# Expert weights of a streaming-encoder layer loaded as 2 MB runs of two ring slots

## The diff under test

Two neighbouring slots are loaded by one transfer, so each partition gets 16 KB in one run, from a source that is laid out so on the host (`expert_units` puts the two units of a partition behind one another; this is outside the device's time). There are 192 transfers of 2 MB in place of 384 of 1 MB. A transfer waits until both of its slots are free, adds to the semaphore of the even slot, and TensorE waits on that semaphore for either unit. The order of the work, the ring and the dense and gate loads stay as they are.

```diff
@@ moe_source, load_moe, load_pass
-            return a["moe"][pair, u].rearrange("i p (k f) -> (i p) k f", k=4)
+            return a["moe"][pair, u // TWO].rearrange("i p f -> (i p) f")
...
-                sp.dma_start(as_rows(slot, 4), moe_source(i, u)).then_inc(arrived[slot], 16)
+                sp.dma_start(ring[:, slot:slot + TWO, :].rearrange("p u f -> p (u f)"), moe_source(i, u))\
+                  .then_inc(arrived[slot], 16)
...
-                    for u in range(RING, PAIR_UNITS + RING):
+                    for u in range(RING, PAIR_UNITS + RING, TWO):
-                        sp.wait_ge(s["unit"], CREDIT + PAIR_UNITS * (before + i) + (u - RING + 1))
+                        sp.wait_ge(s["unit"], CREDIT + PAIR_UNITS * (before + i) + (u - RING + TWO))
@@ the first twelve units
-            for u in range(RING):
+            for u in range(0, RING, TWO):
                 if u < DENSE_RING:
-                    i = max(j for j in range(len(dense_units)) if j % DENSE_RING == u)
+                    i = max(j for j in range(len(dense_units)) if j % DENSE_RING in (u, u + 1))
                     sp.wait_ge(s_dense, dense_used(i))
                 else:
                     sp.wait_ge(s_dense, DENSE_END)
@@ experts (TensorE)
-                    pe.wait_ge(arrived[slot], 16 * (2 * i + (u // RING + 1)))
+                    pe.wait_ge(arrived[slot - slot % TWO], 16 * (2 * i + (u // RING + 1)))
@@ expert_units (host)
-    return units
+    return np.ascontiguousarray(units.reshape(PAIRS, PAIR_UNITS // TWO, TWO, P, ROW).transpose(0, 1, 3, 2, 4))\
+        .reshape(PAIRS, PAIR_UNITS // TWO, P, TWO * ROW)
```

More of the change, by code:

```diff
@@ L55 @@
 PAIR_UNITS = 24
+TWO = 2
 LAGS = 3 * P
@@ L333, in load_pass @@
                             load_moe(i + 1, u - PAIR_UNITS, arrived)
-                for u in range(RING, PAIR_UNITS):
-                    sp.wait_ge(s["unit"], CREDIT + PAIR_UNITS * (before + PAIRS - 1) + (u - RING + 1))
+                for u in range(RING, PAIR_UNITS, TWO):
+                    sp.wait_ge(s["unit"], CREDIT + PAIR_UNITS * (before + PAIRS - 1) + (u - RING + TWO))
                     load_moe(PAIRS - 1, u, arrived)
```

## What the kernel has to compute

```python
# 256 tokens, D_MODEL 2048, 32 experts with a hidden width of 512
for e in range(N_EXPERTS):
    hid = jax.nn.silu(t @ w1[e]) * (t @ w3[e])
    out = out + combine[:, e:e + 1] * (hid @ w2[e])
```

## Baseline

| | |
|---|---|
| time, median of 3 runs | 1586.71 us (1583.26 to 1586.95) |
| the profiled execution: time, span | 1586.93 us, 1585.2 us |
| PE (TensorE) busy | 1538.2 us (97%) |
| DVE (VectorE), ACT (ScalarE) busy | 303.9 us, 192.2 us |
| moved by DMA | 498.86 MB in 73057 packets |
| loads of expert weights | 384 of 1024 KB, median 19.1 us from issue to landing |
| chain that ended last | PE 84%, DMA 13% (loads of expert weights 10%) |

### Its profile

The page is one execution under the profiler, slowest core; times in us unless marked ns, Lnnn a source line. Parts: engine busy times, 40 slices in busy tenths (PEclk is TensorE's granted clock), DMA queues, the critical chain, the costliest instruction groups (busy, mean ns, idle before and its releaser), DMA issues.

```text
span 1585.2 us, 20817 instructions
## 1 busy us (share of the span) xinstructions
PE 1538.2 (97%) x8498; PEld 897.5 (57%) x8498; DVE 303.9 (19%) x582; ACT 192.2 (12%) x355; POOL 16.1 (1%) x29
## 2 busy tenths in 40 slices
PE   7999999999999999999999999999999999997998
PEld 3344588886445745655655655655655655652443
DVE  0005244106303111112112012012012012011011
ACT  1101111100004011011011011011011011010200
POOL 0001100000000000000000000000000000000000
PEclk9999999999999999999999999999999999999999
DMA  9723633654434899999999999999999999999500
GB/s 321 293 82 119 192 120 120 199 177 161 159 133 186 338 422 422 422 422 422 422 423 422 422 422 422 421 422 422 422 422 422 422 422 422 422 420 421 233 27 26
DMA packets 73057, 498.86 MB, mean 315 GB/s; under 512 B 8520, under 2 KB 8680, under 8 KB 17216
## 3 DMA queue, kind: packets, MB, share of 16 engines
q1 hardware_dynamic: 71136, 492.86, 77.3%
q0 software_dynamic: 976, 2.63, 0.9%
q10 hardware_dynamic: 912, 2.90, 0.5%
HBM read 494.68 MB, written 3.67 MB: 314 GB/s over the span
## 4 chain that ended last, share of the span: by engine, by line
PE 84%; DMA 13%; issue 1%; DVE 1%; ACT 0%; SPq 0%; ACTq 0%
PE ps L1258 19%; PE ps L1279 14%; PE ps L1105 10%; DMA ring<-in_moe 10%; PE ps L1092 8%; PE ps L1240 8%; PE ps L1222 7%; PE ps L1145 7%; PE ps L1319 7%; DMA ring<-in_w_in 3%; PE ps L1015 1%; PE ps L968 1%; ACT work L574 0%; PE ps L1031 0%; PE ps L1207 0%
## 5 line engine op out<-in xcount | busy, mean ns | idle before, releaser
L1258 PE MATMUL ps<-ring,xT 128*64 128x256 f32 x4096 | 449.1, 380 | 7.2 <-DMA ring<-in_moe 7.0
L1258 PEld LDWEIGHTS ps<-ring,xT 128*64 128x64 f32 x4096 | 291.3, 137 | 160.3 <-DMA ring<-in_moe 14.4
L1279 PE MATMUL ps<-ring,work 128*64 128x512 f32 x1024 | 230.5, 596 | 15.7 <-ACT work L574 12.4
L1092 PE MATMUL ps<-ring,xT 128*128 128x512 f32 x384 | 171.5, 608 | 4.6 <-DMA ring<-in_w_in 3.6
L1105 PE MATMUL ps<-xT,ring 128*128 128x256 f32 x768 | 171.7, 379 | 0.0
L1279 PEld LDWEIGHTS ps<-ring,work 128*64 128x64 f32 x1024 | 76.1, 137 | 155.9 <-issue 140.4
L1105 PEld LDWEIGHTS ps<-xT,ring 128*128 128x128 f32 x768 | 143.1, 190 | 18.6
L914 DVE TENSOR_TENSOR h<-ps,h 128x512 f32<-128x512 f32 x128 | 88.5, 692 | 282.6 <-PE ps L1240 282.6
L1092 PEld LDWEIGHTS ps<-ring,xT 128*128 128x128 f32 x384 | 74.3, 195 | 98.1 <-issue 93.7
L1240 PE MATMUL ps<-bias,work 128*128 128x512 f32 x256 | 122.7, 612 | 0.0
L1222 PEld LDWEIGHTS ps<-work,xn 128*128 128x128 f32 x1024 | 115.6, 192 | 6.2 <-issue 6.2
(11 more groups left out here) (174 smaller groups left out, 500.9 us busy)
## 6 DMA issues: line engine op xcount, KB each, us to landing
ring<-in_moe SPq DMA_DIRECT2D x384, 1024.0 KB, 19.1
ring<-in_w_in SPq DMA_DIRECT2D x32, 768.0 KB, 4.4
ring<-in_w_in SPq DMA_DIRECT2D x16, 1024.0 KB, 28.9
ring<-in_wo SPq DMA_DIRECT2D x16, 1024.0 KB, 4.8
ring<-in_gate SPq DMA_DIRECT2D x16, 1024.0 KB, 23.5
ring<-in_w_in SPq DMA_DIRECT2D x16, 512.0 KB, 3.8
xT<-in_xT SPq DMA_DIRECT2D x4, 512.0 KB, 9.2
h<-in_x SPq DMA_DIRECT2D x2, 1024.0 KB, 45.0
```

Of the source, the lines that this page charges most:

```text
L1092: m = nc.tensor.matmul(ps[:, b, :], xT[:, k, t * P:(t + 1) * P], w[:, n * 512:(n + 1) * 512], start=(k == 0), stop=(k == KT - 1))
L1258: m = nc.tensor.matmul(ps[SLOTS * half:SLOTS * (half + 1), 2 + 2 * e + w, 0:SUB], xg[:, k, SLOTS * e:SLOTS * (e + 1)], rows[:, kk, SUB * h ...
L1279: m = nc.tensor.matmul(ps[SLOTS * e:SLOTS * (e + 1), 4 + c, :], hidT[:, e, k % 2, SLOTS * (k // 2):SLOTS * (k // 2 + 1)], rows[e][:, k, :] ...
```

## A guess before measuring

The prediction took DMA transfers to bound the expert stage. Refills 1.7 us later, less 4.6 us from a higher rate, summed to -2.9 us, giving 1584 us with a range of 1573 to 1590 us.

## On the chip

Run time went down by 0.84%.

The kernel takes 1571.4 us (median of 4 runs, 1570.83 to 1572.94) against 1585.99 us for the kernel before, run beside it: 14.6 us less. The ratio of the two is 0.9916 (95% interval 0.99 to 0.9932), which by itself would be 13.3 us (10.8 to 15.9); it is not the ratio of the medians. The profiled execution took 1571.87 us, with a span of 1570.1 us against 1585.2 us.

What follows compares the result with a forecast made beforehand.

Steps and rivals of the forecast that it cites:

- DMA sets the pace of the expert stage: Expert stage: DMA engines never idle from 540 us, 422 GB/s, 59.6 us a pair of experts against TensorE's 58.3 us.
- the refills begin 1.7 us later: Full ring: DMA waits for two free slots, not one, so the 372 refills and what hangs on them come 1.7 us later.
- the coarser waits cost little else: Late pairs: last starved step needs both units anyway, DMA keeps over a unit in hand at pair start; little further cost.
- fewer packets or transfers raise the rate by 0.5%: Expert refills, 924 us: less fixed cost per packet or transfer lifts 422 to 424 GB/s, an estimated gain of 4.6 us.
- TensorE's own pace bounds the gain at some 13 us: Expert stage: 16 unstarved pairs of 58.3 us would end it some 13 us earlier; even 430 GB/s gives no more.
- The strongest way to the other side: Expert loads: 422 GB/s is the path's limit, 16 KB rows drain less evenly, rate falls 0.5%, time 1593 us.

## Review

### Why the prediction was right and wrong

The main cause: a transfer's row (one partition's run of bytes) adds 9.4 ns to the time of the DMA engine that moves it, on top of its bytes; the change halved the rows of the expert weights, and the stage in which they arrive was paced by DMA (loads landed 59.6 us apart for each pair of experts, and TensorE needs 58.3 us). With transfers of 2 MB in rows of 4, 8 and 16 KB the rate in the stage was 410, 422 and 428.5 GB/s, and the kernel took 1614.99, 1586.95 and 1571.4 us.

The gain in four steps, each as the time from the first matmul of the first expert pair to the landing of the last load that TensorE waits for, read from one trace of each kernel:

| kernel | that time, us | step, us |
|---|---|---|
| before: 1 MB transfers, 8 KB rows, wait for one slot | 921.08 | |
| wait for two slots, both transfers still of 1 MB | 922.84 | +1.76 |
| the two made one transfer of 2 MB, still 8 KB rows | 922.28 | -0.56 |
| rows of 16 KB: the changed kernel | 908.42 | -13.86 |

That is 12.66 us of the 14.6 us by which the medians differ. Nothing shows the rest to be an effect of the change: in the two traces 2.0 us lay ahead of the experts, in unchanged code, 1.05 us of them in the first wait for weights, and for part of that stretch the granted clock was lower in the trace of before (0.94 against 0.99 from 60 to 80 us). In later sets the kernel before took 1583.35 us (19 runs) and 1583.04 us (7 runs), 12 us over the 1571.4 us.

- Forecast: DMA sets the pace of the expert stage (59.6 us a pair against TensorE's 58.3 us). Right. Its loads landed 59.6 to 59.7 us apart in the late pairs of the kernel before, and the time followed the rate in every variant.
- Forecast: the refills begin 1.7 us later, and all that hangs on them. Right. With the waits alone changed the load landed 1.76 us later, and the kernel took 1.0017 times as long (1.0006 to 1.0027).
- Forecast: the coarser waits cost little else, and DMA keeps over a unit in hand. Right as to the cost. With the waits alone changed the DMA share was 1.01 and the rate 422 GB/s all through the stage. TensorE did meet its loads earlier, from the sixth pair on and not the ninth, without moving the end. No pair began with a wait: in the late ones TensorE first used 14 units in 24.4 us, while DMA at 2.485 us a unit lands 9.8, so by this estimate some 4 were in hand at the start.
- Forecast: fewer packets or transfers raise the rate by 0.5%, to 424 GB/s, worth 4.6 us. This is the step that failed. The rate rose by 1.5%, to 428.5 GB/s, worth 13.9 us, and the packets (rows) did it, not the transfers. The term had the right sign and a third of its size, and so the sum was -2.9 us in place of 1.7 - 13.9 = -12.2 us, where the stage measured -12.66 us. The prediction had no row on a fixed cost and said so, chose a small number, and left open whether it is paid by packet or by transfer; the rows that it had from the kernel before could not give it, as its expert loads all had one size of row.
- Forecast: TensorE's own pace bounds the gain at some 13 us. Right, and the change comes close to it: 15 pairs at 58.32 us each, then one wait of 0.83 us. But the range ended at 1573 us, about where that bound lies below the median of before (1586.7 - 13 = 1573.7); it left no room for the spread of the kernel before itself, whose medians were 1583.04 to 1586.71 us from set to set, and 1571.4 us fell outside.
- The strongest way to the other side, 422 GB/s as a limit of the path, did not come about: rows of 16 KB passed it.

That next to nothing was won by fewer transfers is shown in both directions. 2 MB transfers in 8 KB rows stayed at 422 GB/s and took 1.0019 times the time before (1.0008 to 1.003). 1 MB transfers in 16 KB rows, of 64 even or 64 odd partitions, ran at 429 GB/s and took 0.9933 times (0.9916 to 0.9949). What 184 more transfers cost up to the last awaited load was 0.56 us in one comparison and 1.46 us in the other, 3 and 8 ns each; differences so small are not settled by one trace each.

The traces show that the cost of a row is the same over three sizes (4, 8 and 16 KB). They do not show what it consists of, nor whether it is spent on the side that reads, on the side that writes or in the engine between them: in these runs both sides had rows of one size, and no run took that apart.

### What to carry to other kernels

Where the DMA engines are busy all of the time and an engine waits for their loads, count the rows (one partition's contiguous bytes) on each engine, not the transfers: here time per MB was 2.410 us and 9.4 ns for each of 4, 8 or 16 rows. Then compare with the next engine's own pace, which bounds what can be won: here 59.6 us against 58.3 us a pair. At 428.5 GB/s a pair still takes DMA 58.7 us (24 x 2.447), a little more than TensorE, but the twelve units in store carry TensorE to the last pair; so still longer rows could give back no more than the 0.83 us that it waits there. Coarser transfers are paid for at the start of a full ring, where the first refill waits for two slots: 1.7 us.

### What the hardware showed beyond the question

Half the partitions can mean half the rate, with the DMA engines shown as busy. Rows of 16 KB in transfers to partitions 0 to 63 and 64 to 127 in turn moved 212 GB/s, and the kernel took 2498.73 us; the same rows in transfers to the 64 even and the 64 odd partitions in turn moved 429 GB/s, and it took 1572.97 us. The DMA share was 1.01 in both, so a full share doesn't mean a full rate. The two runs differ only in which partitions, and with them which rows of the source, go together in a transfer. The order of the source is an unlikely cause, since other transfers that read 1 MB or 2 MB in one piece ran at 422 and 428.5 GB/s; so it is most likely the path to the partitions that binds. The Trainium skill, SBUF — State Buffer, section "Door 1: The DMA port swizzle", states that each of 16 ports serves 8 partitions and that partitions 0 to 63 are on 8 of them, 64 to 127 on the other 8; half the ports for each transfer agrees with half the rate here, while the even partitions reach all 16.
